# Modulation groups moved between TensorE and VectorE in the front, and a first expert layer that opens with one token block

### What does this kernel compute?

```python
for l in range(DEPTH):
    mod  = jnp.split((sc  @ ada_w[l] + ada_b[l])[:, None, :], N_MOD, axis=-1)   # sc  = silu(c)
    modc = jnp.split( scc @ ada_w[l] + ada_b[l],              N_MOD, axis=-1)   # scc = silu(c_ctx)
    h  = modulate(rms_norm(x,  norm1_g[l]), mod[0],  mod[1])
    hc = modulate(rms_norm(xc, norm1_g[l]), modc[0], modc[1])
    y, yc = mixer(h, hc)            # layer 0: softmax attention and a 31-tap convolution, then w_out
    x  = x + mod[2] * y
    h2 = modulate(rms_norm(x, norm2_g[l]), mod[3], mod[4])
    x  = x + mod[5] * peer_ffn(h2)
    ...                             # the same for the context xc
# peer_ffn: q = h @ w_q; s = q . sub_keys (2 x 128 scores a head); top 16 of each half, top 16 of the
# 256 sums; then for each chosen expert e: gate[e] * gelu(h . u[e]) * v[e], summed
```

### What does the change do?

Group 6 goes from TensorE to VectorE, so that VectorE has six groups (0, 4, 5, 7, 8, 6) and TensorE four (1, 2, 3, 9). VectorE computes group 7 straight behind the attention loop, ahead of its wait for the convolution's sum; group 8 in three pieces between the steps of the layer norm and behind `outputs(0)`, into the free buffers `prob` and `probT`; group 6 between the later `outputs`. TensorE no longer computes a group in the last two turns of the attention loop; it turns group 7 before the second halves of the first four output tiles. Group 9's weights go to buffer 0 once group 7 is done. In the expert layer head 0's queries, transposes and scores are done for block 0 first (128 columns, into `pq`), and then for block 1 (into `pt`), with ScalarE's copies per block.

```diff
-    BY_VECTOR, BY_TENSOR = [0, 4, 5, 7, 8], [1, 2, 3, 6, 9]
+    BY_VECTOR, BY_TENSOR = [0, 4, 5, 7, 8, 6], [1, 2, 3, 9]
...
+        def part_of(g, who):
+            return (prob, probT)[who][:].rearrange("p x n -> p (x n)") if g == 8 else part[:, who, :]
...  GpSimd: loads
-            pool.wait_ge(m_tensor, 4)
-            pool.dma_start(aw[2], t["ada_w"][9]).then_inc(p_loaded[2], 16)
+            pool.wait_ge(m_vector, 4)
+            pool.dma_start(aw[0], t["ada_w"][9]).then_inc(p_loaded[0], 16)
...  TensorE: attention loop and behind it
-                if u >= len(UNITS):
-                    modulate(3, A[1], range(4 * (u - len(UNITS)), 4 * (u - len(UNITS)) + 4))
...
+            pe.wait_ge(m_fin, 3)
+            turn_part(3)
             for i in range(4):
                 tile(2, i, range(4, KT))
-            pe.wait_ge(m_fin, 3)
-            turn_rows(3)
             for i in range(4, KT):
                 tile(2, i, whole)
                 if i == 5:
-                    turn_part(3)
-            modulate(4, A[1], range(4))
+                    turn_part(4)
+            modulate(3, A[1], range(4))
             ...
-            modulate(4, A[1], range(4, KT))
-            turn_part(4)
-            turn_rows(4)
+            modulate(3, A[1], range(4, KT))
+            turn_part(5)
+            turn_rows(3)
...  VectorE
             taps(CONV_T * TAPS)
+            dve.wait_ge(m_pturned, 3)
+            mod_finish(fin, 0, (2,), pc[:, 32:48].rearrange("p (n c) -> p n c", c=2))
+            modulate(3, range(2 * KT))
             dve.wait_ge(c_sum, 1)
             ...
+            modulate(4, range(0, 4))
             dve.wait_ge(c_sum, 2)
             ...
-            dve.wait_ge(m_pturned, 3)
-            mod_finish(fin, 0, (2,), pc[:, 32:48].rearrange("p (n c) -> p n c", c=2))
+            modulate(4, range(4, 9))
...
             outputs(0)
-            modulate(3, range(0, 8))
+            modulate(4, range(9, 16))
             outputs(1)
-            modulate(3, range(8, 16))
-            modulate(4, range(0, 2))
+            modulate(5, range(0, 8))
             outputs(2)
-            modulate(4, range(2, 10))
+            modulate(5, range(8, 16))
             outputs(3)
-            modulate(4, range(10, 16))
...  expert layer, TensorE
+            def first_queries(b):
+                bank = (pq, pt[:].rearrange("p (a k) n -> p a (k n)", a=2))[b]
+                for i in two:
+                    g = tile(0) + i
+                    pe.wait_ge(w_loaded[g % RING], 16 * (g // RING + 1))
+                    for k in range(KT):
+                        last = nc.tensor.matmul(bank[:, i, 0:P], wring[:, g % RING, k * P:(k + 1) * P], hT[:, k, first_cols(b)],
+                                                start=(k == 0), stop=(k == KT - 1))
+                    if b == 1:
+                        last.then_inc(acc_ready, 1)
+                if b == 0:
+                    last.then_inc(s_fq, 1)
+            def first_scores(b):
+                pe.wait_ge(s_fqc, b + 1)
+                pe.wait_ge(s_keys[0], 16)
+                if b == 1:
+                    pe.wait_ge(s_first, 1)
+                for i in two:
+                    last = nc.tensor.matmul(psc[:, b, i, :], qT[:, i, b * P:(b + 1) * P], keys[:, 0, i, :], start=True, stop=True)
+                last.then_inc(s_fs if b == 0 else s_sc, 1)
...
-                queries(0, 0)
-                queries(0, 1)
-                scores(0)
-                for n in range(2 * BLOCKS):
-                    ...                              # transposes of hT into pY
+                for b in range(BLOCKS):
+                    first_queries(b)
+                    for n in (2 * b, 2 * b + 1):
+                        ...                          # the same transposes
+                    first_scores(b)
...  expert layer, ScalarE: per block, copy qT, (block 0: copy its scores), copy the two transposes, (block 1: copy its scores)
...  expert layer, VectorE: the first top-k waits for block 0's scores alone
-                    if opening and s == 0:
-                        dve.wait_ge(opening.s_first, 1)
+                    if s == 0:
+                        dve.wait_ge(opening.s_first if opening else s_first, 1)
```

More of the change, by code:

```diff
@@ L267, in front_phase @@
         aw = [awr[:, 0, :], awr[:, 1, :], awr[:, 2, :], arena[:, 0:KT * 512]]
-        slot = {0: 0, 1: 1, 2: 2, 3: 3, 4: 0, 5: 1, 6: 2, 7: 0, 8: 1, 9: 2}
+        slot = {0: 0, 1: 1, 2: 2, 3: 3, 4: 0, 5: 1, 6: 2, 7: 0, 8: 1, 9: 0}
         part = sb("mod_part", [P, 2, 512], ctx=c)
@@ L393, in turn_part @@
                     for x in two:
-                        last = mm(pc[:, 8 * g + 2 * q + x:8 * g + 2 * q + x + 1], part[:, x, q * P:(q + 1) * P],
+                        last = mm(pc[:, 8 * g + 2 * q + x:8 * g + 2 * q + x + 1], part_of(g, x)[:, q * P:(q + 1) * P],
                                   ones[:, 0:1], start=True, stop=True)
@@ L690, in _ @@
                              bias=vecs[:, V_LNB + i:V_LNB + i + 1]).then_inc(c_mix, 1)
-            take_rows(3, A[1])
             act.wait_ge(acc_ready, first[2])
@@ L697, in _ @@
             a.activation(rs[:, XX], rs[:, XX], ACT.Sqrt).then_inc(r_root, 1)
-            take_rows(4, A[1])
+            take_rows(3, A[1])
             act.wait_ge(m_fin, 5)
@@ L716, in modulate @@
                         landed(dve, g)
-                        if i >= 1:
-                            dve.wait_ge(m_pturned, i)
-                    w, to = aw[slot[g]][:, k * 512:(k + 1) * 512], part[:, who, :]
+                        if g == 8:
+                            dve.wait_ge(at["o"], len(UNITS))
+                        elif i >= 1:
+                            dve.wait_ge(m_pturned, i if i < 5 else i - 1)
+                    w, to = aw[slot[g]][:, k * 512:(k + 1) * 512], part_of(g, who)
                     if k == 0:
@@ L853, in _ @@
                 v.tensor_tensor(hT[:, k, CX], xT[:, k, CX], rs[:, XX], ALU.mult).then_inc(r_y, 1)
-            dve.wait_ge(m_pturned, 5)
-            dve.wait_ge(m_rturned, 5)
+            dve.wait_ge(m_pturned, 6)
+            dve.wait_ge(m_rturned, 4)
             mod_finish(fin, 0, (3, 4), pc[:, 48:80].rearrange("p (n c) -> p n c", c=2))
@@ L931, in peer_phase @@
             sem(f"p{l}_{x}") for x in ("tr", "tre", "sc", "sce", "top", "hot", "exp", "den", "gate"))
+        s_fq, s_fqc, s_fs, s_first = (sem(f"p{l}_{x}") for x in ("fq", "fqc", "fs", "first"))
         s_keys = [sem(f"p{l}_keys{j}") for j in range(2)]
@@ L1050, in _ @@
             else:
-                queries(0, 0)
-                queries(0, 1)
-                scores(0)
-                for n in range(2 * BLOCKS):
[L1055 to L1060, removed]
+                for b in range(BLOCKS):
+                    first_queries(b)
+                    for n in (2 * b, 2 * b + 1):
+                        if n >= 2:
+                            pe.wait_ge(s_tre, n - 1)
+                        for k in range(4):
+                            last = nc.tensor.transpose(pY[:, n % 2, k * P:(k + 1) * P],
+                                                       hT[:, 4 * (n % 2) + k, first_cols(n // 2)], ident)
+                        last.then_inc(s_tr, 1)
+                    first_scores(b)
                 for h in range(1, HEADS_AHEAD):
@@ L1128, in _ @@
             else:
[L1129 to L1133, removed]
+                for b in range(BLOCKS):
+                    if b == 0:
+                        act.wait_ge(s_fq, 1)
+                    else:
+                        act.wait_ge(acc_ready, tile(0) + 2)
+                    bank = (pq, pt[:].rearrange("p (a k) n -> p a (k n)", a=2))[b]
+                    nc.scalar.copy(qT[:, :, b * P:(b + 1) * P], bank[:, :, 0:P]).then_inc(s_fqc, 1)
+                    if b == 1:
+                        act.wait_ge(s_fqc, 2)
+                        act.sem_inc(acc_free, 2)
+                    if b == 0:
+                        act.wait_ge(s_fs, 1)
+                        nc.scalar.copy(S[:, 0, b], psc[:, b]).then_inc(s_first, 1)
+                    for n in (2 * b, 2 * b + 1):
+                        act.wait_ge(s_tr, n + 1)
+                        nc.scalar.copy(H2[:, n // 2, (n % 2) * 512:(n % 2 + 1) * 512], pY[:, n % 2, 0:512]).then_inc(s_tre, 1)
+                    if b == 1:
+                        act.wait_ge(s_sc, 1)
+                        nc.scalar.copy(S[:, 0, b], psc[:, b]).then_inc(s_sce, 1)
                 for h in range(1, HEADS_AHEAD):
```

### What does the profiler show before the change?

The page is one execution under the profiler, slowest core; times in us unless marked ns, Lnnn a source line. Parts: engine busy times, 40 slices in busy tenths (PEclk is TensorE's granted clock), DMA queues, the critical chain, the costliest instruction groups (busy, mean ns, idle before and its releaser), DMA issues. The chain is left out here.

```text
span 2577.9 us, 25405 instructions
## 1 busy us (share of the span) xinstructions
PE 2356.0 (91%) x7658; PEld 1279.9 (50%) x7658; DVE 1719.1 (67%) x4232; ACT 1155.1 (45%) x3145; POOL 880.8 (34%) x802
## 2 busy tenths in 40 slices
PE   9999999999998999899989998899999988888787
PEld 5776445643563434454545444478755443334222
DVE  4846988876667656757677766564547666666665
ACT  2352558753545444544444444411424444444444
POOL 0000444443444433444344444100114434444442
PEclk9999999999999999999999999999999999999999
DMA  9332999999999999999999999596069999999997
GB/s 374 133 115 88 400 426 426 406 427 426 397 425 427 426 426 406 424 426 425 425 426 422 424 426 427 237 356 215 24 240 378 427 427 426 427 426 427 427 427 320
DMA packets 146682, 949.72 MB, mean 368 GB/s; under 512 B 16496, under 2 KB 22128, under 8 KB 44272
## 3 DMA queue, kind: packets, MB, share of 16 engines
q0 software_dynamic: 112608, 834.72, 77.3%
q1 hardware_dynamic: 33936, 113.37, 11.8%
HBM read 946.98 MB, written 1.05 MB: 368 GB/s over the span
## 5 line engine op out<-in xcount | busy, mean ns | idle before, releaser
L1094 PE MATMUL pY<-uv,diag 128*128 128x512 f32 x3072 | 1454.9, 611 | 181.8 <-ACT diag L1158 176.4
L1313 DVE SCALAR_TENSOR_TENSOR uv<-uv,H 128x1024 f32<-128x1024 f32 x768 | 939.9, 1224 | 558.8 <-DMA uv<-uv_dram,idx 550.0
L1000 POOL DMA_INDIRECT uv<-uv_dram,idx x768 | 858.9, 1118 | 1297.1 <-PE pY L1094 1101.2
L1094 PEld LDWEIGHTS pY<-uv,diag 128*128 128x128 f32 x3072 | 557.8, 192 | 950.4 <-issue 514.2
L1150 ACT ACTIVATE gelu<-dots 128x1 f32<-128x1 f32 x768 | 154.9, 202 | 895.0 <-DVE uv L1313 890.6
L1158 ACT ACTIVATE diag<-cst,coef 128x128 f32<-128x128 f32 x768 | 308.3, 401 | 72.1 <-ACT coef L1154 1.9
L1154 ACT ACTIVATE coef<-gelu,gate 128x1 f32<-128x1 f32 x768 | 226.3, 295 | 28.1 <-ACT gelu L1150 0.4
L1023 PE MATMUL pqs<-hT,wring 128*128 128x256 f32 x544 | 122.7, 379 | 1.3 <-PEq L71 1.3
L1023 PEld LDWEIGHTS pqs<-hT,wring 128*128 128x128 f32 x544 | 103.2, 190 | 28.8 <-issue 16.4
L127 PE MATMUL plh<-hT,wring 128*128 128x256 f32 x512 | 112.4, 380 | 1.6 <-PEq L71 1.6
L127 PEld LDWEIGHTS plh<-hT,wring 128*128 128x128 f32 x512 | 96.7, 190 | 15.7 <-issue 2.9
(11 more groups left out here) (432 smaller groups left out, 2129.1 us busy)
## 6 DMA issues: line engine op xcount, KB each, us to landing
wring<-peer_q_dram SPq DMA_DIRECT2D x36, 512.0 KB
arena<-ada_w_dram POOLq DMA_DIRECT2D x8, 2048.0 KB, 10.3
wring<-w_in_dram SPq DMA_DIRECT2D x24, 512.0 KB
aw<-ada_w_dram POOLq DMA_DIRECT2D x6, 2048.0 KB, 9.3
uv<-uv_dram,idx POOLq DMA_INDIRECT x768
arena<-ada_w_dram SPq DMA_DIRECT2D x12, 1024.0 KB
arena<-hg_zz_dram SPq DMA_DIRECT2D x16, 512.0 KB
wring<-hg_zz_dram SPq DMA_DIRECT2D x16, 512.0 KB
```

The lines of the kernel that those rows point to most:

```text
L1000: nc.gpsimd.indirect_dma_start(out=uv[:, n % SLOTS, :], out_offset=None, in_=t[f"uv{l}"], in_offset=bass.IndirectOffsetOnAxis(ap=idx[:, s ...
L1094: last = nc.tensor.matmul(pY[:, b, half * 512:(half + 1) * 512], diag[:, n % DIAGS, :], uv[:, n % SLOTS, D + half * 512:D + (half + 1) * 512],
L1313: v.scalar_tensor_tensor(out=uv[:, j, 0:D], in0=uv[:, j, 0:D], scalar=1.0, in1=H2[:, own, :], op0=ALU.mult, op1=ALU.mult, accum_out=dots[: ...
```

### How fast was the old version?

| what | us or share |
|---|---|
| median of three runs | 2577.99 (2573.48 to 2583.95) |
| the profiled execution, its span | 2579.65, 2577.9 |
| TensorE busy | 2356.0 (91%) |
| VectorE busy | 1719.1 (67%) |
| ScalarE busy | 1155.1 (45%) |
| gathers' queue, share of the 16 DMA engines | 77.3% |
| VectorE's dot products (L1313): busy, idle before them by a DMA | 939.9, 550.0 |
| VectorE's modulation multiply-adds in the front (L724), one | 0.744 |

### What happened to the run time?

New time over old: 0.9966, so close to no change.

The changed kernel takes 2569.05 us (median of nine runs, 2565.31 to 2571.78) against 2577.66 us (nine runs, 2573.48 to 2583.95): 8.6 us less, a ratio of 0.9966 with an interval of 0.9955 to 0.9977, or 5.9 to 11.6 us. That is faster by a third of a per cent, inside the range that was given and on the side that was forecast; the forecast gain was 5 to 6 us.

The account below looks back on a forecast made before the run. One serial chain across engines was taken to bound the first 250 us, with a DMA-bound gather stream behind. Front 2 to 3 us plus opening some 3 us gave 5 to 6 us less: 2572.5 us, range 2565 to 2580.

Parts of the forecast that it names:

- a gain ahead of the first gather is kept to the end: Expert layer behind the first top-k: a stream that moves as a whole, so the opening's saving reaches the end nearly in full.
- VectorE's group 7 would fill the gap: Behind the attention loop: group 7, some 10.4 us, fills VectorE's 11.24 us idle gap; the correction starts only about 0.6 us earlier.
- most of the wait for the second sum would go: Front, behind the correction: TensorE, now ahead, removes most of VectorE's 3.76 us wait, about 2 us more.
- Group 7's turn ahead of the output tiles: Front, before the output tiles: this added turn, estimated at 2 us, gives back part of the gain.
- A front gain of 2 to 3 us: At the front's end: all of the front's savings and losses summed to 2 to 3 us.
- the turn of rows and the wait for a group between the output tiles: Front, between the output tiles: the turn and the wait for group 7 go; no size given.
- The opening's 3 us: Start of the expert layer: the first top-k, at 249.14 us before, gains some 3 us from the opening.
- The 32 records at 128 columns: Opening, head 0's queries: about 4.2 us instead of 7.14 at 256 columns, since eight 128-column records took 1.04 us.
- the transposes put before the scores: Opening, before the scores: they cost about as much as the half microsecond that half-size copies save.
- The sum: Whole kernel: 5 to 6 us earlier, 0.2% of the whole, little more than the scatter of the runs before.
- The way to slower: Group 7 overruns the gap ahead of the correction and later dummies delay gathers: about 2584 us; slower by over 0.5%, chance 0.04.

### Why was the prediction right in its sum, and where its terms were off?

The main cause of the measured outcome: the gathers start earlier, and the whole program behind them moves with them. Mean of two traces each, the first top-k (VectorE's choice of the best keys, which makes the indices of the first gathers) moved from 250.15 to 242.38 us, 7.8 us, and the time fell by 8.6 us (5.9 to 11.6). With the front alone changed the first top-k was 6.1 us earlier and the time 4.6 us lower (2.3 to 6.7); with the opening alone 3.3 and 2.8 us (-0.5 to 5.7).

- **That a gain ahead of the first gather is kept to the end.** Right. Five kernels (the change, its front alone, its opening alone, and the change with 1 and with 11 dummy matmuls at the front's end instead of 4) moved the first top-k by 3.3 to 8.9 us and the time by 2.8 to 10.1 us, and each shift lies within the interval of the time.
- **That VectorE's group 7 would fill the gap, so that only about 0.6 us come from the 7.2 us of TensorE's work removed there.** Right. From the last row maximum of the attention loop to the convolution's correction it was 16.0 us (170.82 to 186.80) and is now 15.2 (171.42 to 186.58): 0.8 us. The correction now waits 0.15 us, for group 7 itself. The 0.6 did not follow from the numbers beside it: sixteen instructions at 0.67 us are 10.7 us and would leave 0.5 of the gap of 11.24, and the 10.4 us that were written leave 0.8. Group 7 took 10.2 us (176.27 to 186.43).
- **That most of the wait for the second sum would go, about 2 us.** Right: from the correction to the next step 5.18 us before, 3.45 now, 1.7 us. TensorE's second sum now ends at 189.50 us, and VectorE comes to it at 190.03, from four pieces of group 8. Group 7's turn ahead of the output tiles gave 0.4 us back (7.83 to 8.21 us up to the first `outputs`, the step that adds the output tiles to the residual).
- **A front gain of 2 to 3 us.** Too small, and the step is named: the turn of rows and the wait for a group between the output tiles were said to go, but got no size in the sum. In the trace before they show 0.8 us (the turn, 202.98 to 203.79) and 1.2 us (TensorE's wait ahead of 212.19). From the first `outputs` to the second norm's sum it was 28.55 us (199.81 to 228.36) and is now 26.22 (198.24 to 224.46), 2.3 us more. The four pieces make 0.8 + 1.7 - 0.4 + 2.3 = 4.4 us; from the last row maximum to the second norm's gains (its scale factors, 234.96 us before and 231.06 now) the same two traces show 64.14 and 59.64 us, 4.5.
- **What the prediction had no term for: the clock at the front's end.** The front ends with dummy matmuls on TensorE, which finished behind VectorE's and ScalarE's last work already before the change (238.16 against 237.24 us). In both traces of the changed kernel TensorE's clock fell to its lower level among them, and they took 5.38 us instead of 3.68; this took back 1.55 us between the gains and the first query (4.49 to 6.04). With one dummy instead of four the queries started 2.6 us earlier, counted from the gains, but ran in part at the lower clock themselves (5.64 us instead of 3.81), and the top-k came only 0.8 us earlier.
- **The opening's 3 us.** Right in kind, a quarter too small: from the first query to the first top-k 9.69 us before, 5.57 now, 4.1 us. The 32 records at 128 columns took 3.81 us where 4.2 were estimated from transposes, and the transposes put before the scores cost nothing, since ScalarE copied the queries meanwhile: from the queries' end to the scores it was 0.74 us before and is 0.71 now. The prediction had set them against the smaller copies, and so left out what the half-size scores and copies give: from the scores' start to the top-k 1.81 us before, 1.05 now.
- **The sum.** In the first pair of traces: 4.5 - 1.55 + 4.1 = 7.1 us, less 0.6 because the attention loop of the changed kernel's trace happened to end later (171.42 against 170.82 us), is the 6.5 us between the first top-ks, against 5 to 6 predicted. Two sizes too small and one loss not foreseen nearly cancelled, so that the sum came out near is in part luck. Nor was 5 to 6 us more than the runs before scatter by, as was said: those three span 10.5 us (2573.48 to 2583.95).
- **Why 8.6 and not 6.5.** The trace that the prediction read was a good case of the kernel before. A second trace of that kernel shows its clock at 0.50 in the output tiles, where the turn of a modulation group and the last two tiles behind it took 2.82 and 9.61 us instead of 1.95 and 7.15. From the last row maximum to the gains it was 67.49 us instead of 64.14, and its first top-k came at 251.16 us instead of 249.14. A second trace of the changed kernel gave 242.08 us, 9.1 us earlier. The median's 8.6 lies between the two pairs.
- **The way to slower.** It did not come. Group 7 overran the end of TensorE's sum by 2.4 us (186.43 against 184.03), but still ended 0.4 us before the old start of the correction. The later dummies ahead of the weighted sums held no slot back for long: the fifth to the sixteenth dot product stay 6.2 to 6.3 us earlier than before.

What stays open: between the first and the last dot product of the two layers the two traces of the kernel before are 2.3 to 5.3 us longer than the two of the changed kernel. The first layer's 512 steps explain part of it in one trace at most: they took 1385.5 and 1383.3 us before, 1383.9 us twice after. From there to the last dot product of the second layer it was 912.2 and 912.6 us before and 909.8 and 908.6 after, in code that the change leaves alone. Both executions of the kernel before lay 2 us above its median, and kernels with part of the change lie between, so 1 or 2 us of the gain may belong there. No run shows a reason for it.

### What carries over to other kernels?

Where a long stream is bound by its transfers, look for the gain in what stands before its first transfer, and follow each removed piece to the next instruction in order on the engine that takes it over: of 7.2 us taken from TensorE beside a gap, 0.8 came out at that place. When only one block's indices are needed to start a stream, compute that block alone first, if loading the weights twice costs little: here half the columns took 53% of the time, and both halves together 7.55 us (3.81 and 3.74) against 7.14. Sum every piece that the text names; a wait that is said to go and gets no size is a miss in waiting.

### What was not expected of the hardware?

TensorE's clock fell to its lower level near the end of the front for a few microseconds in seven of the eight traces, at three places. With the old front it fell in the output tiles: in the second trace of the kernel before (212 to 220 us, granted 0.50 and 0.68) and, for a shorter time, with the opening alone changed (0.76 and 0.82); in the first trace of the kernel before it stayed at 1.00 there. In all five traces with the new front it fell in the gap behind the attention loop, where TensorE now waits (180 to 184 us, 0.58 in the changed kernel). In the four of these that also have the new opening it fell a second time at the front's end, whether 1, 4 or 11 dummies stood there (232 to 236 us, 0.68 in the changed kernel); with the front alone changed it did not.

In front of each fall stood waits or matmuls of one or two columns. They stood in the first trace of the kernel before as well, a wait of 1.24 us and sixteen records of one-column matmuls, and there the clock stayed up.

What it costs depends on what stands there: 3.3 us in the output tiles of the second trace of the kernel before, 1.7 us in the dummies. In the gap it cost nothing in four traces, where VectorE's group 7 ended later anyway; with the front alone changed it lasted longer, VectorE had to wait 0.37 us for the second sum, and from the last row maximum to the gains it was 60.58 us instead of 59.64. So one trace of one kernel can be 3 us off in a stage of 65 us, and a prediction of 5 us that rests on a single trace inherits that.
